# Embedding stages: projections into the accumulators ahead of the second gate, that gate and the closing norm by token halves

**Profiler page.** How to read it: one execution, slowest core, us unless ns; L and a number is a source line. 1 busy time by engine, 2 the same in 40 slices (tenths; PEclk the granted TensorE clock), 3 DMA queues, 4 the chain that set the end, 5 groups by cost and what they waited for, 6 DMA issues and landing times.

```text
span 3348.2 us, 39649 instructions
## 1 busy us (share of the span) xinstructions
PE 3234.9 (97%) x16403; PEld 2716.0 (81%) x16403; DVE 1819.5 (54%) x2383; ACT 1525.9 (46%) x1923; POOL 181.7 (5%) x297
## 2 busy tenths in 40 slices
PE   8999999979999999999999999999999999999998
PEld 6888888867888887878898888887788788977886
DVE  5456455475455455454565554664654655645545
ACT  4344444454444344343434443465543544555533
POOL 0000000021000000011000000012100000122000
PEclk9999999989999999999999999999999999999999
DMA  6544555533555545565555555654465455734553
GB/s 208 188 163 160 202 175 194 186 105 113 186 188 196 188 139 179 186 200 189 163 188 177 189 179 187 190 156 126 142 200 183 160 186 175 193 124 132 192 186 109
DMA packets 324031, 576.23 MB, mean 172 GB/s; under 512 B 45385, under 2 KB 130460, under 8 KB 323724
## 3 DMA queue, kind: packets, MB, share of 16 engines
q1 hardware_dynamic: 321324, 566.71, 52.4%
q0 software_dynamic: 2384, 6.64, 0.8%
q10 hardware_dynamic: 144, 0.35, 0.0%
HBM read 571.53 MB, written 1.09 MB: 171 GB/s over the span
## 4 chain that ended last, share of the span: by engine, by line
PE 87%; DVE 7%; ACT 4%; issue 1%; DMA 1%; POOL 1%; SPq 0%; DVEq 0%; ACTq 0%
PE up L1699 19%; PE up L1701 19%; PE up L1700 19%; PE acc L1699 8%; PE acc L1701 8%; PE acc L1700 8%; DVE w_lo L994 3%; ACT w_hi L582 2%; PE up L2017 1%; POOL units L2384 1%; DVE xT_lo L1106 1%; PE acc L1796 0%; ACT xT_hi L647 0%; PE acc L2242 0%; PE acc L1780 0%
## 5 line engine op out<-in xcount | busy, mean ns | idle before, releaser
L994 DVE TENSOR_TENSOR w_lo<-raw,w_hi 128x2048 fp32r<-128x2048 f32 x543 | 1234.9, 2275 | 1297.5 <-ACT w_hi L582 1289.2
L582 ACT ACTIVATE w_hi<-raw 128x2048 fp32r<-128x2048 f32 x543 | 1032.8, 1903 | 1390.4 <-PE up L1701 1035.3
L1699 PE MATMUL up<-w_hi,xT_hi 128*128 128x512 f32 (+1 forms) x2492 | 978.6, 393 | 31.8 <-DVE xT_lo L1106 18.7
L1701 PE MATMUL up<-w_hi,xT_lo 128*128 128x512 f32 (+1 forms) x2492 | 970.9, 390 | 0.0
L1700 PE MATMUL up<-w_lo,xT_hi 128*128 128x512 f32 (+1 forms) x2492 | 970.8, 390 | 0.0
L1699 PEld LDWEIGHTS up<-w_hi,xT_hi 128*128 128x128 f32 x2492 | 469.6, 188 | 134.5 <-issue 21.3
L1701 PEld LDWEIGHTS up<-w_hi,xT_lo 128*128 128x128 f32 x2492 | 469.8, 189 | 96.5
L1700 PEld LDWEIGHTS up<-w_lo,xT_hi 128*128 128x128 f32 x2492 | 470.1, 189 | 93.6
L1699 PE MATMUL acc<-w_hi,ff_hi 128*128 128x512 f32 x1216 | 480.7, 395 | 3.5 <-DVE ff_lo L1133 3.5
L1701 PE MATMUL acc<-w_hi,ff_lo 128*128 128x512 f32 x1216 | 474.1, 390 | 0.0
L1700 PE MATMUL acc<-w_lo,ff_hi 128*128 128x512 f32 x1216 | 473.4, 389 | 0.0
(11 more groups left out here) (299 smaller groups left out, 2209.4 us busy)
## 6 DMA issues: line engine op xcount, KB each, us to landing
raw<-in_ffn_down SPq DMA_DIRECT2D x88, 1024.0 KB, 4.9
raw<-in_ffn_gate SPq DMA_DIRECT2D x80, 1024.0 KB, 5.1
raw<-in_ffn_up SPq DMA_DIRECT2D x80, 1024.0 KB, 5.1
raw<-in_ffn_wi SPq DMA_DIRECT2D x80, 1024.0 KB, 5.2
raw<-in_ffn_wo SPq DMA_DIRECT2D x44, 1024.0 KB, 4.9
raw<-in_w_in SPq DMA_DIRECT2D x38, 1024.0 KB, 5.1
raw<-in_conv_w_in SPq DMA_DIRECT2D x24, 1024.0 KB, 5.1
raw<-in_w_in SPq DMA_DIRECT2D x44, 256.0 KB, 4.6
```

What stands on the lines that cost most here:

```text
L582: nc.scalar.activation(w_hi[n % RING][:, 0:c], raw[n % RING][:, 0:c], ACT.Copy).then_inc(hi_ready, 1)
L994: nc.vector.tensor_tensor(w_lo[n % RING][:, 0:c], raw[n % RING][:, 0:c], w_hi[n % RING][:, 0:c].bitcast(F32), ALU.subtract).then_inc(lo_re ...
L1699: pe.matmul(ps, lh, rh, start=start, stop=False)
L1701: return pe.matmul(ps, ll, rh, start=False, stop=stop)
```

**Old kernel.**

- Time, median of 3 runs: 3350.34 us (3349.77 to 3355.75)
- Profiled execution: 3349.96 us, span 3348.2 us
- TensorE (PE) busy: 3234.9 us, 97% of the span
- VectorE (DVE), ScalarE (ACT) busy: 54%, 46%
- Chain that ended last: PE 87%, DVE 7%, ACT 4%
- Split of a whole weight tile, mean of one: 1.90 us on ACT (L582), 2.28 us on DVE (L994)
- Mean granted TensorE clock, 3319 to 3326 us: 0.76
- Mean granted TensorE clock, 2620.5 to 2630 us: 1.00

**Computes.**

```python
for i in range(DEPTH_2):                      # 2
    h = h + 0.5 * swiglu_2(rms_norm_2(h, norm_g[i, 0]), ffn1_wi[i], ffn1_wo[i])
    ...                                       # attention of three kinds
    h = h + 0.5 * swiglu_2(rms_norm_2(h, norm_g[i, 2]), ffn2_wi[i], ffn2_wo[i])
    h = h + jax.nn.sigmoid(rms_norm_2(h, norm_g[i, 3]) @ w_ple_gate[i]) * (p[i] @ w_ple[i])
return rms_norm_2(h, final_norm)
```

**Modification.** For each embedding stage, the two projections come one after the other, ahead of the second half's gate, and write to `acc` (four banks: two halves of columns by two of tokens); the tiles are loaded in that order. The second half's gate goes to `up[2]` and `up[3]`, all of token half 0 first. The first stage transposes token half 0 of the new `x` for the next norm between the last two groups of matmuls, and the second half of tokens is gated within the next norm's code. After the second stage the squares, the root, the result and the store are done by token halves. Bank credits are no longer used in the stage.

`token_half` is as before: it multiplies one token half by one tile (12 matmuls for a gate tile).

```diff
@@ -434,11 +434,8 @@
                 return t + [down_tile(wo, CW * j) for j in range(4)]
             if s[0] == "ple":
                 wg, wp = A["w_ple_gate_2"][s[1]], A["w_ple_2"][s[1]]
-                t = []
-                for c in range(2):
-                    t += [cols_tile(wg[512 * h:512 * h + 512, :], 4, 512 * c, 512) for h in range(2)]
-                    t += [cols_tile(wp, 2, 512 * c, 512)]
-                return t
+                gate_c = [[cols_tile(wg[512 * h:512 * h + 512, :], 4, 512 * c, 512) for h in range(2)] for c in range(2)]
+                return gate_c[0] + [cols_tile(wp, 2, 512 * c, 512) for c in range(2)] + gate_c[1]
             return []
...
@@ -555,13 +552,14 @@
                     load(n0 + j, t)
             if plan[-1][0] == "final":
-                sp.wait_ge(fin_ready, seen.next(fin_ready))
-                res = xn
+                for t in range(NT):
+                    sp.wait_ge(fin_ready, seen.next(fin_ready))
+                    sp.dma_start(out[0, t * P:(t + 1) * P, :], xn[:, t, :]).then_inc(stored, 16)
+                sp.wait_ge(stored, 16 * NT)
             else:
                 sp.wait_ge(x_ready, QUARTERS * (1 + sum(s[0] not in ("norm", "tables", "final") for s in plan)))
-                res = x
-            sp.dma_start(out[0].rearrange("(t p) d -> p t d", p=P), res[:]).then_inc(stored, 16)
-            sp.wait_ge(stored, 16)
+                sp.dma_start(out[0].rearrange("(t p) d -> p t d", p=P), x[:]).then_inc(stored, 16)
+                sp.wait_ge(stored, 16)
         @block.scalar
...
@@ -629,13 +627,21 @@
                 parts_hi(KD, row)
             starting = [True]
+            gated, held = [], []
             def norm_xs(row):
-                for t in range(NT):
+                def square(t):
                     act.wait_ge(x_ready, seen.next(x_ready, 2))
                     nc.scalar.activation(xn[:, t, :], x[:, t, :], ACT.Square, scale=float(D) ** -0.5,
                                          accum_out=ss[:, t:t + 1]).then_inc(ss_ready, 1)
+
+                behind = bool(gated)
+                for t in range(NT):
+                    if t == 1 and behind:
+                        gated.pop()()
+                    if t == 1 or not behind:
+                        square(t)
                     if t == 0:
                         arrive()
                         if starting[0]:
...
@@ -649,12 +655,16 @@
                                                         scale=gains[:, k, row:row + 1])
                         last.then_inc(xhi_ready, 1)
                     if t == 0:
+                        if behind:
+                            square(t)
                         arrive()
                         if starting[0]:
                             split_hi(1)
                 if starting[0]:
                     split_hi(2)
                     starting[0] = False
+                if held:
+                    split_hi(held.pop() + RING)
                 settle()
             def product_hi(par):
...
@@ -932,24 +942,48 @@
                 late.append(n0 + MIX_DOWN + 2)
                 owed.append(n0 + MIX_DOWN + 3)
-            def ple(s, n0, bank0):
+            def ple(s, n0, then):
+
+                def sigmoid(t, bank, dst):
+                    return nc.scalar.activation(dst[:], up[bank][:], ACT.Sigmoid, scale=rstd[:, t:t + 1])
+
+                def squares(t, c):
+                    cols = slice(512 * c, 512 * c + 512)
+                    return nc.scalar.activation(xn[:, t, cols], x[:, t, cols], ACT.Square, scale=float(D) ** -0.5,
+                                                accum_out=ss[:, 2 * t + c:2 * t + c + 1])
+
                 act.wait_ge(ple_turned, seen.next(ple_turned))
-                nc.scalar.activation(hT_hi[:, 0], up[(bank0 + 2) % 4][:].rearrange("p (k n) -> p k n", k=2),
+                nc.scalar.activation(hT_hi[:, 0], up[2][:].rearrange("p (k n) -> p k n", k=2),
                                      ACT.Copy).then_inc(ple_hi_ready, 1)
                 act.wait_ge(rs_ready, seen.next(rs_ready))
-                for c in range(2):
-                    consumed(n0 + 3 * c)
-                    consumed(n0 + 3 * c + 1)
-                    if c:
-                        act.wait_ge(ple_step, seen.next(ple_step))
-                    for t, dst in enumerate((gate, prod)):
-                        last = nc.scalar.activation(dst[:], up[(bank0 + 4 * c + t) % 4][:], ACT.Sigmoid,
-                                                    scale=rstd[:, t:t + 1])
-                    last.then_inc(gate_ready, 1)
-                    if c == 0:
-                        consumed(n0 + 2)
-
-                owed.append(n0 + 5)
+                consumed(n0)
+                consumed(n0 + 1)
+                sigmoid(0, 0, gate)
+                sigmoid(1, 1, prod).then_inc(gate_ready, 1)
+                consumed(n0 + 2)
+                consumed(n0 + 3)
+                act.wait_ge(ple_step, seen.next(ple_step))
+                if not then:
+                    for t in range(NT):
+                        squares(t, 0)
+                act.wait_ge(ple_gated, seen.next(ple_gated))
+                sigmoid(0, 2, gate).then_inc(gate_ready, 1)
+
+                def second_half():
+                    act.wait_ge(tile_used, seen.next(tile_used))
+                    sigmoid(1, 3, prod).then_inc(gate_ready, 1)
+
+                if then:
+                    consumed(n0 + 4)
+                    gated.append(second_half)
+                    held.append(n0 + 5)
+                    return
+                act.wait_ge(x_ready, seen.next(x_ready, 2))
+                squares(0, 1).then_inc(ss_ready, 1)
+                act.wait_ge(tile_used, seen.next(tile_used))
+                second_half()
+                act.wait_ge(x_ready, seen.next(x_ready, 2))
+                squares(1, 1).then_inc(ss_ready, 1)
             bank = 0
             for i, (s, n0) in enumerate(zip(plan, first)):
...
@@ -1084,14 +1115,19 @@
                 settle()
             starting = [True]
+            gated = []
             def norm_xs(row, then):
+                behind = bool(gated)
                 for t in range(NT):
                     add_half(t)
                     if t == 1:
                         added()
-                    arrive()
+                    if t == 1 or not behind:
+                        arrive()
+                    if t == 1 and behind:
+                        gated.pop()()
                     if starting[0] and t == 0:
                         dve.wait_ge(setup_pe, seen.next(setup_pe))
                         nc.vector.tensor_copy(gains[:, :, 0:G_ROWS],
...
@@ -1620,40 +1656,60 @@
                                                           ALU.add, ALU.min, nmax[b][:, t:t + 1])
                 last.then_inc(nmax_ready, 1)
-            def ple(s, n0, bank0):
+            def ple(s, n0, then):
+
+                def gated_half(t, g):
+                    step(nc.vector.tensor_tensor(g[:], g[:], acc[2 + t][:], ALU.mult))
+                    nc.vector.tensor_tensor(x[:, t, 512:], x[:, t, 512:], g[:], ALU.add).then_inc(x_ready, QUARTERS // NT)
+
                 dve.wait_ge(ple_hi_ready, seen.next(ple_hi_ready))
-                nc.vector.tensor_tensor(hT_lo[:, 0], up[(bank0 + 2) % 4][:].rearrange("p (k n) -> p k n", k=2),
+                nc.vector.tensor_tensor(hT_lo[:, 0], up[2][:].rearrange("p (k n) -> p k n", k=2),
                                         hT_hi[:, 0].bitcast(F32), ALU.subtract).then_inc(ple_lo_ready, 1)
-                for c in range(2):
-                    consumed(n0 + 3 * c)
-                    consumed(n0 + 3 * c + 1)
+                consumed(n0)
+                consumed(n0 + 1)
+                dve.wait_ge(gate_ready, seen.next(gate_ready))
+                consumed(n0 + 2)
+                for t, g in enumerate((gate, prod)):
+                    last = nc.vector.tensor_tensor(g[:], g[:], acc[t][:], ALU.mult)
+                step(last)
+                for t, g in enumerate((gate, prod)):
+                    last = nc.vector.tensor_tensor(x[:, t, 0:512], x[:, t, 0:512], g[:], ALU.add)
+                last.then_inc(ple_step, 1)
+                dve.wait_ge(ple_step, seen.next(ple_step))
+                consumed(n0 + 3)
+                dve.wait_ge(gate_ready, seen.next(gate_ready))
+                gated_half(0, gate)
+
+                def second_half():
+                    dve.wait_ge(tile_used, seen.next(tile_used))
                     dve.wait_ge(gate_ready, seen.next(gate_ready))
-                    dve.sem_inc(bank_free, 2)
-                    if c == 0:
-                        consumed(n0 + 2)
-                    for t, g in enumerate((gate, prod)):
-                        if c:
-                            dve.wait_ge(acc_done, seen.next(acc_done, QUARTERS // NT))
```

(104 more changed lines are left out.)

**Estimate beforehand.** TensorE, busy 97% of the span, was taken to bound the kernel. Gains of 4.4 us in the last stage and 5 us in the first summed to 9.4 us, giving 3341.0 us, range 3337.5 to 3345.0.

**Effect.**

| | before | after |
|---|---|---|
| Median of 9 runs each | 3353.32 us (3349.77 to 3357.08) | 3342.80 us (3338.11 to 3343.66) |
| Profiled execution, span | 3349.96, 3348.2 us | 3338.11, 3336.3 us |
| First stage's transposes of `p` to the second's | 699.2 us | 692.8 us |
| Second's transposes of `p` to the end of the span | 44.9 us | 39.4 us |

A forecast was written before the change was run, and what follows sets the result against it.

The forecast's parts named there:

- both of its terms: Last stage: store issued 4.0 us earlier plus about 0.4 for the smaller store, 4.4 us; first stage: 5 us.
- The credit wait: TensorE's waits for bank credits, 2.0 us in the first stage and 1.97 in the second, were to go.
- a wait of 0.7 us for the last gate tile's split: Last gate tile, now split behind the first sigmoids: token half 0 was to wait some 0.7 us.
- The slow matmuls behind the credit wait: Second stage: nine matmuls at 0.43 us instead of 0.23 behind the credit wait, costing 1.8 us.
- The tail: Behind the last stage's matmuls: one half's norm beside the other's matmuls, both roots in turn; store issued 4.0 us earlier.
- The store: End of the last stage: the smaller store was to save about 0.4 us.
- The first stage: First embedding stage: credit and input waits go (3.7 us); with some of the lower clock gone, 5 us in all.
- The wait of 3.2 us for the residual: First stage: to become two of about 1.6 us, since VectorE puts a weight split before each gated half.
- part of the lower clock: First stage: only some of the lower clock was taken to go, within the gain of 5 us.
- The strongest way to the other side: New waits of VectorE's queue (0.7, 1.6, 1.7 us) keep the clock low, eat both gains and add 2 us: 3352.

The follow-up runs named there:

- the four experiments: Kernel before with projections moved alone, 0.9988, or waits filled with useless matmuls, 0.9995; kernel after with closing norm whole, 0.9978, or one store, 3341.42 us (one run).

**Why the prediction was right, and which of its terms were not.**

The forecast was 3341.0 us, faster by more than 0.2%; measured were 3342.80 against 3353.32 us, ratio 0.9963 [0.9953, 0.9973]. That the time came so near is in part luck. The gain was forecast at 9.4 us from a median of 3350.34, which rose by 3.0 us with six more runs; it was 10.5 between the medians and 11.9 between the profiled executions, and both of its terms were too small (5.5 us for 4.4 in the last stage, 6.4 for 5 from the first stage on).

**Main cause: the token halves, in both stages.** Moving the projections into the accumulators ahead of the second gate, alone, brought 1.7 us within the first stage and 1.3 in the last, ratio 0.9988 [0.9979, 0.9997]. The full change brought 6.3 and 5.5 there. So 8.8 of 11.8 us came with the halves, added to the moved projections; the halves without that move were not run. In the last stage, each step on top of the one before:

| Last stage, transposes of `p` to the end | us | step |
|---|---|---|
| before | 44.9 | |
| projections moved | 43.6 | 1.3 |
| and the second gate, with its squares, by token halves | 42.3 | 1.3 |
| and the closing norm by halves | 40.7 | 1.6 |
| and the store by halves (the full change) | 39.4 | 1.3 |

In the first stage TensorE's waits went from 6.9 us to 5.4 with the projections moved and to 2.8 with the halves as well. With the projections moved alone, it still ran 12 matmuls at 0.43 us each behind a wait of 2.46 us; with the halves the granted clock was 1.00 all through the stage. Which of the halves there, the gate's or the transposes', does how much no run separates. Part of the gain is clock: 1.6 us came back in the last stage when the credit wait of the kernel before was filled with useless matmuls, and in the first stage an estimate is 2.2, the 6.3 us less the 4.1 by which the waits shrank.

**The credit wait.** The forecast said that it goes and that a wait of 0.7 us for the last gate tile's split comes: measured 0.66 us in each stage. The slow matmuls behind the credit wait were priced at 1.8 us; 1.6 came back when that wait was filled. The forecast said that TensorE would end 3 us earlier in the last stage: its last matmul began 2.8 us earlier against the stage's transposes (29.1 us behind them instead of 31.9). This alone does not bring the end nearer by as much: with the projections moved alone it began 3.8 us earlier and the end came 1.3 us earlier, for the moved work had covered the sigmoids and the first product of gate and projection.

**The tail.** The last result was forecast 4.0 us earlier; it was 4.1 (36.3 us behind the transposes instead of 40.4). This step was right, the root of one half beside the matmuls of the other included.

**The store was mis-sized.** Forecast were 0.4 us for the smaller last store, for which the forecast named no row; with one store in place of two the stage took 1.3 us longer, and from issue to landing 1024 KB took 4.0 us and 512 KB 2.7. The Trainium skill, page "DMA: Bandwidth & Descriptors", section "Anatomy of one DMA — SWDGE (gpsimd) path", puts a transfer at a fixed part and a part by bytes, 436 GB/s there for one issued by GpSimd; by that rate 512 KB less is an estimate of 1.2 us, and the trace, of a store issued by SyncE, agrees with 1.3.

**The first stage was sized too low.** Forecast were 5 us, 3.7 of them waits and so 1.3 the clock; the stage itself gained 6.3, 4.1 of them waits and an estimated 2.2 the clock. The wait of 3.2 us for the residual was to become two of about 1.6; they were 0.50 and 1.57 us, the first shorter since TensorE came to it 1.0 us after VectorE's split had ended (2631.33 and 2630.38). The sum did not take off the new wait for the split, 0.66 us there. And the forecast left part of the lower clock in: none was left.

**The strongest way to the other side** was that the new waits keep the clock low. Those for the split and for the second half of `x` came nearly as named (0.66 and 1.57 us for 0.7 and 1.6), the one for the first half was shorter (0.50), and the clock did not fall behind any of them.

**What to carry to other kernels.**

Work that is moved off a wait may have been hiding something: with the projections ahead, TensorE was done with the last stage 3.8 us earlier and the stage 1.3, because the sigmoids and the first product then stood bare. Cut a serial tail (sigmoid, add, squares, root, scale, store) in two along the rows that it is independent in: here the first half's squares and root ran beside the last matmuls, and its store beside the second half's root, for 2.9 of the 5.5 us of the last stage. Price the last store by its bytes, from two sizes in the trace.

**What the runs showed of the hardware that was not expected.**

The same wait did not always cost the clock. In the kernel before, TensorE waited 2.0 us for credits in both stages: in the first the granted clock stayed 1.00 from 2620.5 to 2630 us, in the last it was 0.76 from 3319 to 3326, and matmuls ran at the lower level (1.2 GHz, one per 0.43 us). In these two stages it fell behind waits of 2.46 us both times, behind 0.50, 0.66 and 1.57 in no case. Eight transposes took 1.97 us behind a wait of 3.2 us in the kernel before, but 1.09 behind one of 2.86 with the projections moved alone. Filled with useless matmuls, the wait of the last stage no longer lowered it, and 1.6 us came back, about as much as moving the projections saved there. The Trainium skill, page "TensorE: Matmul & The Clock Gate", section "What's actually happening", says that "the default state is throttled, and activity releases the throttle"; the filled wait agrees with it, at 1.00. Why the first stage's 2.0 us went unpunished no run here shows.

The length of a wait alone does not decide it, and neither does the place. In code ahead of both stages, which the change leaves alone, TensorE waited 1.92 us near 805 us. Behind it the matmuls kept their pace in the kernel before and in the kernels of the four experiments, and seven of them ran at about 0.43 us each in the kernel after. Busy time from 805 to 811 us (columns as above, the granted clock behind POOL), before and after:

```profile
805.00:811.00 6.00, 5.62 (x29) 4.78 (x30) 3.38 (x11) 3.32 (x11) 0.00 (x0) 1.00 0.54 175
```

```profile
805.00:811.00 6.00, 5.45 (x21) 4.50 (x22) 2.64 (x8) 1.52 (x4) 0.00 (x0) 0.72 0.54 175
```

So what the clock costs or gives back behind one wait of about 2 us, such as the 1.6 us above, was seen in one execution of a kernel and need not come in every one.
